# Routing of a mixture of experts: pair counts first, logits by strips, second expert's weights behind the barrier

**Profiler page.** How to read it: one execution, slowest core, us unless ns; L and a number is a source line. 1 busy time by engine, 2 the same in 40 slices (tenths; PEclk the granted TensorE clock), 3 DMA queues, 4 the chain that set the end, 5 groups by cost and what they waited for, 6 DMA issues and landing times. The chain is left out here.

```text
span 1520.6 us, 18585 instructions
## 1 busy us (share of the span) xinstructions
PE 1295.4 (85%) x6622; PEld 783.4 (52%) x6623; DVE 577.1 (38%) x1246; ACT 358.0 (24%) x807; POOL 211.0 (14%) x195
## 2 busy tenths in 40 slices
PE   2999996899899679999649999779998955999980
PEld 1567744567745434544235776446774533544530
DVE  0212545677532501111161156267764341111116
ACT  3210002445411111111161000234552110111113
POOL 0000023530100000000120003064100001000004
PEclk9999998999999679999869999999999976999995
DMA  9700004439062769999443000344503214999935
GB/s 352 252 4 4 1 4 166 171 112 322 13 249 83 290 217 342 374 363 372 154 160 110 2 2 4 111 170 161 122 2 133 83 56 176 329 366 367 371 123 213
DMA packets 114568, 262.62 MB, mean 173 GB/s; under 512 B 10280, under 2 KB 19008, under 8 KB 114496
## 3 DMA queue, kind: packets, MB, share of 16 engines
q1 hardware_dynamic: 100816, 211.84, 40.1%
q0 software_dynamic: 8064, 29.36, 5.1%
q10 hardware_dynamic: 5616, 20.45, 3.3%
HBM read 230.38 MB, written 34.41 MB: 174 GB/s over the span
## 5 line engine op out<-in xcount | busy, mean ns | idle before, releaser
L1846 PE MATMUL PS<-W,T 128*128 128x512 f32 x544 | 244.0, 602 | 4.5 <-ACT T L1899 4.5
L1846 PEld LDWEIGHTS PS<-W,T 128*128 128x128 f32 x544 | 104.8, 193 | 136.7 <-issue 131.0
L663 PE MATMUL PS<-W,hT 128*128 128x384 f32 x320 | 129.8, 487 | 0.0
L1864 PE MATMUL PS<-W,T 128*128 128x512 f32 x272 | 126.4, 609 | 1.4 <-ACT T L1923 1.4
L1964 DVE TENSOR_TENSOR T<-PS,T 128x256 f32<-128x256 f32 x34 | 14.5, 426 | 242.9 <-ACT T L1910 242.9
L1516 PE MATMUL PS<-W 128*128 128x512 f32 x240 | 106.5, 593 | 0.0
L630 PE MATMUL PS<-hT,W 128*128 128x512 f32 x192 | 99.5, 600 | 0.0
L1443 POOL DMA_INDIRECT T<-h_rows,T x36 | 34.1, 949 | 393.4 <-PE PS L1836 331.3
L1960 DVE COPY T<-PS 128x1024 f32<-128x1024 f32 x34 | 41.7, 1226 | 120.1 <-PE PS L1864 120.1
L1910 ACT ACTIVATE T<-PS 128x256 f32<-128x256 f32 x34 | 13.1, 386 | 312.9 <-PE PS L1846 312.9
L666 PEld LDWEIGHTS PS<-W,hT 128*128 128x128 f32 x320 | 60.8, 190 | 42.3
(11 more groups left out here) (277 smaller groups left out, 1921.1 us busy)
## 6 DMA issues: line engine op xcount, KB each, us to landing
W<-in_w_gate_up SPq DMA_DIRECT2D x34, 2048.0 KB, 12.4
W<-in_mod_w SPq DMA_DIRECT2D x19, 2048.0 KB, 8.1
W<-in_w_down SPq DMA_DIRECT2D x34, 1024.0 KB, 10.7
y_rows<-T ACTq DMA_DIRECT2D x34, 512.0 KB, 8.6
W<-in_w_in SPq DMA_DIRECT2D x8, 2048.0 KB, 16.1
T<-gate_lines SPq DMA_DIRECT2D x16, 512.0 KB, 8.1
y_rows<-cst SPq DMA_DIRECT2D x1, 7680.0 KB, 33.5
T<-in_mod_w SPq DMA_DIRECT2D x3, 2048.0 KB, 13.6
```

What stands on the lines that cost most here:

```text
L663: pe.matmul(out[:, 0:QW].rearrange("p (j v d) -> p j v d", v=KVH, j=G), lhsT, w[:, 0:QW].rearrange("p (v j d) -> p j v d", v=KVH, j=G), st ...
L1846: last = pe.matmul(PS[:, 2 + par, :], hgT[:, par, k, :], w[:, k, :], start=(k == 0), stop=(k == KC - 1))
L1864: last = pe.matmul(PS[:, 6 + b, :], haT[:, par, col(f)], w[:, f, col(b, 512)], start=(f == 0), stop=(f == 1))
```

**Timings so far.**

- time, median of 3 runs: 1524.95 us (1523.95 to 1527.18)
- the profiled execution: its time: 1522.45 us
- its span in the trace: 1520.6 us
- TensorE matmul busy: 1295.4 us (85%)
- VectorE, ScalarE, GpSimd busy: 577.1, 358.0, 211.0 us
- mean granted TensorE clock: 0.936
- DMA: 262.62 MB, 173 GB/s over the span

**Computes.**

```python
x = x + g1 * (concat([o_a, o_g, o_w]) @ w_out)
h = rms_norm(x, norm2_g) * (1.0 + sc2) + sh2
x = x + g2 * moe(h, router_w, router_b, w_gate_up, w_down)

def moe(h, router_w, router_b, w_gate_up, w_down):      # 16 experts in 4 groups
    scores = sigmoid(h @ router_w)
    sel = scores + router_b
    group_score = top_k(sel.reshape(-1, 4, 4), 2)[0].sum(-1)
    gid = argmax(group_score, -1)
    in_group = (arange(16) // 4)[None] == gid[:, None]
    _, idx = top_k(where(in_group, sel, MASK_VALUE), 2)
    w = take_along_axis(scores, idx, -1); w = w / w.sum(-1)
    combine = sum(one_hot(idx, 16) * w[..., None], 1)
    g, u = split(einsum('nd,edf->nef', h, w_gate_up), 2, -1)
    act = silu(g) * u * combine[..., None]
    return einsum('nef,efd->nd', act, w_down)
```

**Patch.** The router's weights are padded with zeros to 32 columns and become the stationary operand, in four strips of TensorE's columns; the partial sums of the strips, with experts as rows, are copied by ScalarE and added up by one matmul with a selector (`expertsel`), which also turns them to tokens as rows. That last matmul comes one loop step later. In layer 0 the matmuls of the pair counts come before the modulation pieces 2 and 3 and the turn of piece 1, and the turns of pieces 2 and 3 come behind the slots' matmuls. The second expert's two transfers, and the wait for the table that names it, move from the end of the routing block to the head of the experts' block, behind a wait for the first tile's gathered rows.

```diff
-C_END = C_SEL + 2
+C_END = C_SEL + NE
...
+        expertsel = cst[:, C_SEL:C_SEL + NE]
...
+        lgT = hflat[:, 4608:4608 + 2 * P].rearrange("p (s n) -> p s n", s=2)
...
-        rw = carve2(KC * NE).rearrange("p (k n) -> p k n", k=KC)
+        rw = carve2(KC * 32).rearrange("p (k n) -> p k n", k=KC)
...
                 def _(sp):
...
-                    sp.dma_start(rw, router_w.rearrange("(k p) n -> p k n", p=P)).then_inc(s_rw, 16)
+                    sp.wait_ge(s_rpad, 1)
+                    sp.dma_start(rw[:, :, 0:NE], router_w.rearrange("(k p) n -> p k n", p=P)).then_inc(s_rw, 16)
...
-                    sp.wait_ge(s_tab, 1)
-                    load_gate_up(sp, 1, 1, 1)
-                    load_down(sp, 1, 1, 1)
...
                 def _(pool):
+                    pool.memset(rw, 0.0).then_inc(s_rpad, 1)
...
-                    def logits(t):
+                    def logit_strips(t):
                         pe.wait_ge(s_n2c, 2 * t + 2)
                         if t == 0:
                             pe.wait_ge(s_rw, 2 * 16)
+                        if t >= 2:
+                            pe.wait_ge(s_lse, t - 1)
                         for k in range(KC):
-                            last = pe.matmul(PS[:, 6, t * NE:(t + 1) * NE], hTr[:, t % 2, k, :], rw[:, k, :],
-                                             start=(k == 0), stop=(k == KC - 1))
-                        last.then_inc(s_lg, 1)
+                            strip = slice(32 * (k % 4), 32 * (k % 4) + 32)
+                            last = pe.matmul(PS[strip, 7, col(t % 2)], rw[:, k, :], hTr[:, t % 2, k, :],
+                                             start=(k < 4), stop=(k >= 4), skip_group_check=True)
+                        last.then_inc(s_ls, 1)
+
+                    def logits(t):
+                        pe.wait_ge(s_lse, t + 1)
+                        pe.matmul(PS[:, 6, t * NE:(t + 1) * NE], lgT[:, t % 2, :], expertsel,
+                                  start=True, stop=True).then_inc(s_lg, 1)
...
                         project(t, 0)
+                        if t >= 2:
+                            logits(t - 2)
                         if t >= 1:
                             turn_h(t - 1)
                         project(t, 1)
                         if t >= 1:
-                            logits(t - 1)
+                            logit_strips(t - 1)
                     if layer + 1 < DEPTH:
                         next_mod_rows(pe, 0, 0)
                         next_mod_rows(pe, 1, 0)
+                    logits(NT - 2)
                     turn_h(NT - 1)
+                    logit_strips(NT - 1)
                     logits(NT - 1)
                     if layer + 1 < DEPTH:
                         mod_turn(pe, 0, 4, modrow_next, layer + 1)
-                        next_mod_rows(pe, 2, 0)
-                        mod_turn(pe, 1, 4, modrow_next, layer + 1)
-                        next_mod_rows(pe, 3, 0)
-
                     pe.wait_ge(s_cnt, 1)
                     pe.matmul(PS[:, 7, 0:nte], before, top2, start=True, stop=True)
                     pe.matmul(PS[:, 7, nte:2 * nte], all_ones, top2, start=True, stop=True).then_inc(s_rl, 1)
                     if layer + 1 < DEPTH:
-                        mod_turn(pe, 2, 4, modrow_next, layer + 1)
-                        mod_turn(pe, 3, 4, modrow_next, layer + 1)
+                        next_mod_rows(pe, 2, 0)
+                        mod_turn(pe, 1, 4, modrow_next, layer + 1)
+                        next_mod_rows(pe, 3, 0)
                     pe.wait_ge(s_hot, 1)
...
                     last.then_inc(s_slt, 1)
+                    if layer + 1 < DEPTH:
+                        mod_turn(pe, 2, 4, modrow_next, layer + 1)
+                        mod_turn(pe, 3, 4, modrow_next, layer + 1)
...
                             if t >= 2:
-                                act.wait_ge(s_lg, t - 1)
+                                act.wait_ge(s_ls, t - 1)
...
+                    def evac_strips(t):
+                        act.wait_ge(s_ls, t + 1)
+                        if t >= 2:
+                            act.wait_ge(s_lg, t - 1)
+                        act.activation(lgT[:, t % 2, :], PS[:, 7, col(t % 2)], ACT.Copy).then_inc(s_lse, 1)
...
+                        if t >= 2:
+                            evac_strips(t - 2)
                         square(t, 0)
...
+                    evac_strips(NT - 2)
...
                     evac_h(NT - 1)
+                    evac_strips(NT - 1)
                     act.wait_ge(s_lg, NT)
...
                 def _(sp):
...
+                    sp.wait_ge(s_tab, 1)
+                    sp.wait_ge(s_ga[0], 16)
+                    load_gate_up(sp, 1, 1, 1)
+                    load_down(sp, 1, 1, 1)
                     load_gate_up(sp, 2, 0, 2)
...
-    cst[:, C_SEL:C_SEL + 2] = p % 32 == np.arange(2)[None, :]
+    cst[:, C_SEL:C_SEL + NE] = p % 32 == np.arange(NE)[None, :]
```

More of the change, by code:

```diff
@@ L1389, in program @@
                                   "y_done", "y_gated", "y_added"))
-            (s_n2q, s_n2m, s_n2p, s_n2h, s_n2t, s_n2c, s_hs0, s_hs1, s_hs2, s_rw, s_lg, s_rl, s_rg, s_rv, s_cnt,
+            (s_n2q, s_n2m, s_n2p, s_n2h, s_n2t, s_n2c, s_ls, s_lse, s_rpad, s_hs0, s_hs1, s_hs2, s_rw, s_lg, s_rl, s_rg, s_rv, s_cnt,
              s_tab, s_hot, s_slt, s_tok) = (
                 lsem(n) for n in ("norm2_squares", "norm2_mean", "norm2_rstd", "norm2_rows", "norm2_turned",
-                                  "norm2_turned_evac", "h_stored0", "h_stored1", "h_stored2", "router_load", "router_logits",
+                                  "norm2_turned_evac", "router_strips", "router_strips_evac", "router_padded", "h_stored0", "h_stored1", "h_stored2", "router_load", "router_logits",
                                   "router_ranks", "router_sigmoid", "router_vec", "pair_counts", "tile_tables",
```

**Predicted.** TensorE was taken to pace the projection, with waits for counts and gathers behind it. Savings of 3 + 0.7 + 5.3 + 5.9 (layer 0) and 3 + 1.5 + 5.2 (layer 1) made 24.6 us, taken as 22: 1503 us, range 1494 to 1513.

**Outcome.** New time over old: 0.984, so faster.

The changed kernel takes 1501.86 us as the median of 4 runs (1498.27 to 1504.65), beside 1526.07 us for the kernel before (4 runs, 1523.95 to 1528.46). The ratio is 0.984, with a 95% interval of 0.9813 to 0.9866: 24.2 us less, between 20.4 and 28.5 by the interval. The two profiled executions differ by less, 17.8 us in span (1520.6 and 1502.8): that of the kernel before took 1522.45 us, under all four of its timed runs, and that of the changed kernel 1504.65 us, the longest of its four.

A forecast was written before the change was run, and what follows sets the result against it.

The forecast's parts named there:

- the crossing to the experts: Between routing and experts' blocks: gathers without the second expert's 3 MB land in 4.1 us; 5.9 us saved layer 0, 5.2 layer 1.
- the counts: Layer 0 routing: pair counts ahead of modulation rows nearly end VectorE's 6.25 us wait; about 5.3 us stay saved.
- The strips: Output projection: router logits in four strips save about 1 us on each of three token tiles, 3 us a layer.
- the last tile: Projection's last token tile: saves less because ScalarE's copy comes between; about 0.7 us in layer 0, 1.5 in layer 1.
- The way to the other side: Experts' block: late second-expert weights stall the second tile, TensorE stays at half clock, near 1532 us; slower given 0.03.

**Why the prediction was right.**

The time was predicted as 1503 us and came out at 1501.86; the three parts each gave time. Its terms were less exact: they added up to 24.6 us, of which 22 were taken. That the medians differ by 24.2, close to the full sum, is partly luck, since the crossing to the experts gave 3.2 us less than its terms and no run places the last 2 to 5 us of the difference.

**Main cause.** The largest of three gains is the second expert's 3 MB taken out of the way of the first two gathers. With these transfers alone put back ahead of the barrier the kernel took 1510.66 us, 8.8 us more than the changed kernel, and the first expert tile started 10.29 and 10.96 us after the first gather instead of 7.16 and 6.93. In layer 0 the two gathers took 8.7 and 9.5 us to land beside these transfers before the change and 4.5 and 5.3 us after it. With the pair counts put back behind the modulation rows it took 1508.85 us (7.0 more), with the old logits 1507.05 us (5.2 more). 8.8 + 7.0 + 5.2 makes 21.0 of the 24.2 us. In the traces before and after the three are worth 7.9 us (both crossings), 5.2 (the counts, less what came back) and 6.4 (the logits); so no part is small beside the others.

**The strips, predicted at 3 us a layer in the projection, gave 2.5.** That TensorE sets the pace there was right: from TensorE's first instruction to VectorE's last product the projection took 78.76 us before and 76.24 after, in both layers. The strips took 0.65 us where 0.5 was reckoned, and the selector 0.29 for 0.25. For the last tile 1.5 us was predicted in layer 1 and 1.52 measured; in layer 0 it was 0.7, and the stretch became 0.13 us longer. The estimate took the strips at full clock. In the changed kernel's trace the last tile's strips took 1.08 us, against 0.65 in the loop, and the selector 0.61, against 0.29: TensorE was already at 1.2 GHz there (granted clock 0.50). In the variant with the transfers put back and in that with one gather ahead of the barrier, the same strips behind the same two waits ran at full clock (0.65 and 0.40 us), and the stretch took 8.6 us in layer 0, 0.5 less than the 9.13 before. At full clock the term was thus near the 0.7 predicted.

**The counts, predicted at 5.3 us, gave 5.2 in the profiled execution.** VectorE's idle time before the counts' sum fell from 6.25 us to none, and 1 us came back because TensorE finished the modulation rows after the slots' table was ready, as foreseen. In four variants with the same order TensorE came back to full clock in the modulation rows or at the slots' matmuls (2.41 and 3.35 us in two of them, 4.46 in the changed kernel), and the stretch from the sigmoid to the first gather took 19.06 to 19.30 us instead of 21.25. With the old order put back alone, this stretch took 24.47 us, 3.2 us more than in the changed kernel's trace and 5.2 to 5.4 more than in the four variants'. The part is worth 3 to 7 us, by the pair of traces compared; the clock accounts for 2 us of this.

**The crossing, predicted at 5.9 and 5.2 us, gave 4.2 and 3.7: the step that failed.** The forecast let the first tile start when its own gather had landed, 4.1 us after the issue, plus about a microsecond. Two things were wrong with that. What holds the first tile is the barrier, and what holds the barrier is GpSimd's drain (its wait, at the end of the block, for what it has issued), which ends when the last gather issued ahead of it has landed. In the changed kernel's layer 0 the first gather landed at 529.9 us, the second at 532.15, the drain ended at 532.26 and the tile started at 532.55. And the first gather, with the second in flight beside it, took 4.5 us in layer 0 and 5.3 in layer 1 to land, not 4.1; in layer 1 this is the larger part of the miss. With only one gather ahead of the barrier the drain took 5.6 and 4.4 us instead of 6.7 and 6.4, and the tile started 5.65 and 4.50 us after the first gather, 1.5 and 2.4 us sooner; the forecast's terms come to 5.4. So contention was the right reason for the long crossing, and its end was put at the wrong event. It also follows that the change's explicit wait for the gathered rows does nothing: without it the kernel took 1501.18 us, and the transfers were issued 1.8 us behind the barrier as with it.

**The way to the other side did not come.** The second expert's weights were issued 8.85 us after the first gather, not 6, and took 9.6 us to land, 18.5 us behind it; the second tile's products, at 21.2 us, waited 1.12 us for ScalarE's copy as before. The margin was 2.7 us. Of this margin 1.9 us come from the first tile's products, which ran at half clock at first (8.96 us; a later tile's take 7.03).

**What stays open.** The stages touched by the change explain 19.5 us between the two traces, whose spans differ by 17.8, or some 22 with the clock of the other variants in layer 0, and the medians differ by 24.2. The stretches that nothing touched differ between executions by a few microseconds: layer 0's projection began between 414.6 and 418.6 us in six traces of the changed kernel and its variants, and the stretch from layer 0's experts to layer 1's projection took 608.5 to 614.7 us. This goes with the granted clock: in the 30 us that begin 240 us after layer 0's first expert tile it was 0.91 in the three traces with 608.5 to 608.7 us, and 0.75 to 0.78 in the three with 612.7 to 614.7. What lowers the clock there, and whether that is the whole difference, stays open. The difference of a single pair of traces is not exact to less than that; no run separates the last 2 to 5 us.

**What to carry to other kernels.**

Before a block's end, look at which transfers are in flight and at the drains on the barrier's line: here a barrier lasted until the last gather had landed, and 3 MB of weights beside the gathers held all engines back by 3 to 4 us. A transfer that is not needed until some 20 us later, as here, can go behind the barrier. Where one engine's long wait stands behind another engine's work that nobody needs yet, reordering can give most of the wait (5.2 of 6.2 us here), as long as that work still fits into the next gap. Reckon small matmuls behind an idle stretch at either clock: the same strips behind the same waits took 0.65 us in some executions and 1.08 in others, and the gain of a stage varied by a microsecond or two with it.

**What the runs showed of the hardware.**

- GpSimd's drain at the end of a block covers its indirect DMA: it took 9.8 to 10.8 us with two gathers beside 3 MB of weights (the kernel before, and the changed one with the transfers put back), 6.3 to 7.1 us with the two gathers without them (the changed kernel and three variants), and 4.4 to 5.6 us with one. It ended 0.1 to 0.2 us after the last one landed.
- The clock in layer 0's routing differs between executions of the same TensorE instructions: two groups of eight 128x512 modulation matmuls took 1.93 and 1.93 us in one trace (granted clock 0.50), 1.06 and 1.04 us in another (1.00), and the following stretch from the counts to the slots' matmuls 8.70 or 7.67 us.
- Eight float32 matmuls (sixteen rows in the trace) with a stationary operand of 128x32 in four strips and 128 moving columns took 0.65 us at full clock and 1.08 us at half; the eight with a stationary operand of 128x128 and 16 moving columns took 1.85 and 3.60 us. Eight 128x128 transposes beside them took 1.07 us: with 128 stationary columns a row cost 0.12 us with 16 moving columns and 0.13 with 128.
